# Cross-attention queries in another order: two tiles of the second sequence first, four of them between the first items

## Chip, cores and metric

One core of a Trainium2 chip runs the program. The metric is device time in microseconds (us) of one execution, the median of several runs. Before the change it is 2400.47 us (3 runs, 2398.32 to 2404.58).

## The reference

Two layers of an encoder run over two sequences, 512 and 256 tokens, 768 in all, width 1024, float32. Each layer has a mixer (windowed attention beside an mLSTM, then an output product), a memory cross attention, and a routed mixture of 16 experts, each followed by a layer norm of the scaled input plus the stage's output. The change touches only the cross attention:

```python
q = (x @ wq).reshape(B, S, 4, 256)
kv = mem @ wkv                        # 256 memory rows per sequence
k, v = kv[..., :1024], kv[..., 1024:] # 4 heads of 256
s = einsum('bqhd,bkhd->bhqk', q, k) / 16
p = softmax(s)
o = einsum('bhqk,bkhd->bqhd', p, v) @ wo
x = layer_norm(ALPHA * x + o)
```

## The kernel before

Every engine has its program written out by hand, in an order of its own; the engines meet at semaphores. PSUM is eight banks, each with a "filled" and a "drained" counter. A plan (`tile_plan`, L204) deals the tiles out to the banks in the order of its calls; `take` on TensorE (PE) waits until the bank's former tile is drained, `tile_filled` and `tile_drained` are the waits of the others.

**Products in three parts.** A float32 product is made of three products of split operands: high by high, high by low, low by high (`three`, L2061). For each 1 MB weight unit (1024 rows by 256 columns) ScalarE (ACT) copies the high part (`split`, L883, its copy is L894), and VectorE (DVE) subtracts to get the low part (`low_weights`, L1331, its subtraction is L1340). PE waits for the low part (`unit_ready`). Units sit in a ring of three slots. SyncE (SP) loads a unit when the last tile of the unit three places ahead of it in the list `UNITS` (L305) is filled. The order of the units is kv0 to kv7, wq0 to wq3, wx0 to wx2; the last unit, wx3, has a place of its own and is loaded in two transfers right behind wx2 (L671, L672).

**Cross attention, in time.** First PE makes keys and values from the eight kv units. x of the layer so far is transposed chunk by chunk (a chunk is 128 tokens; tiles `x2`, `turn_x2`, transposes at L2081): chunks 2 to 5 ahead of the last kv unit, chunks 0 and 1 behind it, because the low part of these two lies where the memory's high part was. For each transposed tile ACT copies the high part (L877) and DVE subtracts the low part and frees the bank (L1312).

Then come the queries (PE L2309 to L2323): for j = 0 to 7 (128 of the 1024 query columns each, two j to a wq unit) and for both sequences one tile `("qx", j, s)`. The tile of sequence 0 is 24 matmuls of 512 columns, that of sequence 1 is 24 of 256. PE waits for all six chunks of x2 before the first of them. ACT drains each tile (L1108 for sequence 0, L1111 for sequence 1), and behind every second j it splits the unit that is two places further on; DVE makes the low parts of wq2, wq3, wx0 and wx1 in this stretch (L1664), the last of them right before its first work on the items.

Then twelve items (chunk c, pair of heads hp; chunks 0 to 3 are sequence 0, so items 0 to 7). For item i:

- PE makes the scores, `sx` (8 matmuls, L2335), two items ahead;
- DVE takes the maximum (`cross_max`, L1672, L1673), ACT the exponentials with their sum (L1129), and DVE divides (`cross_norm`, L1679, L1682);
- PE transposes the probabilities, `px` (L2081), and ACT drains them (L1144).

Behind item 3 (and 7, and 11) PE multiplies the probabilities of two chunks by the values: four tiles `ox`, 32 matmuls, L2377. ACT and DVE split these into high and low parts. From item 4 on one half of the output product, `wx` (48 matmuls, L2065), follows each item. It needs units wx0 and wx1 for the left half, wx2 and wx3 for the right half.

The low part of x2 for sequence 0 lies where probabilities and their transposes will lie, so sequence 0's queries must be finished before the first item; the low part for sequence 1 lies elsewhere, under the place of wx3's high part.

The order on DVE around items 1 and 2 before the change, with the low parts of two units between the items:

```python
cross_max(0); cross_max(1)
for i in range(12):
    cross_norm(i)
    if i + 2 < 12: cross_max(i + 2)
    if i == 1: low_weights("wx2")
    if i == 2: low_weights("wx3")
    if i % 4 == 3: ...  # low parts of the four ox tiles
```

Of the kernel before, what the change touches and what calls it, by code (L numbers as in the profile page):

```python
# [14 lines left out]
ACT = mybir.ActivationFunctionType  # L15
# [126 lines left out]
QUARTERS = [[("km", 2 * q), ("km", 2 * q + 1)] for q in range(4)] + [[("vm", q, 0), ("vm", q, 1)] for q in range(4)]  # L142

ROUTER_PARTS = ((0, 4), (4, 1), (5, 1))
ROUTER_ORDER = ([("x3", 0, 0), ("x3", 0, 1), ("x3", 1, 0), ("x3", 1, 1), ("wx", 4, 0), ("x3", 2, 0), ("x3", 2, 1), ("rp", (0, 1)),
# [58 lines left out]
def tile_plan(layer, used):  # L204
# [60 lines left out]
    for c in range(2):  # L265
        for h in range(2):
            add(("x2", c, h), every)
    for j in range(KD):
        for s in range(2):
            add(("qx", j, s), every)  # L270
    add(("sx", 0), (0, 1, 2))
    add(("sx", 1), (0, 1, 2))
    for i in range(12):
        if i + 2 < 12:
            add(("sx", i + 2), (0, 1, 2))
        add(("px", i), (3, 4))
        if i % 4 == 3:
            for m in range(4):
                add(("ox", i // 4, m), (3, 4))
        if i >= 4:  # L280
            add(("wx", (i - 4) // 2, i % 2), (5, 6, 7))
# [17 lines left out]
for layer in range(DEPTH):  # L299
# [7 lines left out]
         + [(f"wo{q}", ("wo", q, NC - 1)) for q in range(4)] + [(f"kv{q}", QUARTERS[q][1]) for q in range(8)]  # L307
         + [(f"wq{q}", ("qx", 2 * q + 1, 1)) for q in range(4)]
         + [("wx0", ("wx", NC - 1, 0)), ("wx1", ("wx", NC - 1, 0)), ("wx2", ("wx", NC - 1, 1))])
# [12 lines left out]
def build_program(nc, x_prompt, x_sample, memory, w_kvg, w_in, gate_bias, conv_w, conv_b, attn_sink,  # L322
# [8 lines left out]
    with ExitStack() as ctx:  # L331
# [253 lines left out]
        def bank_of(key):  # L585
            return banks[TILES[now[0]][key][0]]
# [34 lines left out]
        with nc.Block() as block:  # L621
# [209 lines left out]
            def _(act):  # L831
                for l in range(DEPTH):
# [250 lines left out]
                    for q in range(8):  # L1083
# [4 lines left out]
                        for key in QUARTERS[q]:  # L1088
                            if key[0] == "km":
                                drain_copy(key, km[:, key[1], :], 512)  # L1090
                            else:
                                tile_filled(act, key)
                                nc.scalar.activation(vm[:, 2 * key[2]:2 * key[2] + 2, 256 * key[1]:256 * key[1] + 256],
                                                     bank_of(key)[:, :].rearrange("p (m n) -> p m n", m=2), ACT.Copy).then_inc(drain_sem(key), 1)
                                tile_drained(act, key)
                        split(UNITS[UNIT["kv0"] + q + 2][0])
                        if q == 1:
                            act.wait_ge(x_ready, 12 * l + NC)
                            load_ln(1, ln2_g, ln2_b)
                    for c in range(2):  # L1100
                        for h in range(2):
                            high_x(("x2", c, h), c, h)
                    for j in range(KD):
                        for s in range(2):
                            key = ("qx", j, s)
                            tile_filled(act, key)
                            if s == 0:
                                nc.scalar.activation(qx_seq[0][:, j, :, :], bank_of(key)[:, :].rearrange("p (g t) -> p g t", g=2),  # L1108
                                                     ACT.Copy).then_inc(drain_sem(key), 1)
                            else:  # L1110
                                nc.scalar.activation(qx_seq[1][:, j, :], bank_of(key)[:, 0:256], ACT.Copy).then_inc(drain_sem(key), 1)  # L1111
                            tile_drained(act, key)
                        if j % 2:
                            split(UNITS[UNIT["wq0"] + j // 2 + 2][0])
                    def cross_tail(cp):
# [5 lines left out]
                    for i in range(12):  # L1121
# [5 lines left out]
                        for h in range(2):  # L1127
# [6 lines left out]
                            else:  # L1134
                                last.then_inc(drain_sem(key), 1)
                                tile_drained(act, key)
                        if i:
                            c, hp = X_ITEMS[i - 1]
                            key = ("px", i - 1)
# [7 lines left out]
                            tile_drained(act, key)  # L1147
                        if i == 1:
                            split("wx2")
                        if i == 2:  # L1150
                            split("wx3")
                        if i in (7, 9, 11):
                            ln_scale(xl + (i - 7) // 2)
                        if i and (i - 1) % 4 == 3:
                            cross_tail((i - 1) // 4)
                    c, hp = X_ITEMS[11]
                    key = ("px", 11)
# [128 lines left out]
            def _(dve):  # L1286
                for l in range(DEPTH):
# [369 lines left out]
                    for q in range(8):  # L1657
                        if q == 7:
                            for c in range(2, NC):
                                low_x2(c)  # L1660
                        low_weights(UNITS[UNIT["kv0"] + q + 2][0])
                    for c in range(2):
# [362 lines left out]
            def _(pe):  # L2025
                for l in range(DEPTH):
# [277 lines left out]
                    for c in range(2):  # L2304
                        turn_x2(c)
                    for c in range(NC):
                        tile_drained(pe, ("x2", c, 0))
                        tile_drained(pe, ("x2", c, 1))
                    for j in range(KD):  # L2309
                        name = f"wq{j // 2}"  # L2310
                        unit_ready(name)
                        for s in range(2):
                            lo, n = BASE[s] * P, SEQS[s]
                            key = ("qx", j, s)
                            ps = take(key)
                            if s == 0:
                                out = ps[:, :].rearrange("p (g t) -> p g t", g=2)
                                tokens_of = (lambda k: x_hi[:, k, 0:512].rearrange("p (g t) -> p g t", g=2),
                                             lambda k: x2_lo_seq[0][:, k, :, :])
                            else:  # L2320
                                out = ps[:, 0:256]
                                tokens_of = lambda k: x_hi[:, k, 512:T], lambda k: x2_lo_seq[1][:, k, :]
                            done(three(out, columns(name, j % 2 * P, P), tokens_of), key)  # L2323
                    tile_drained(pe, ("qx", KD - 1, 0))
                    tile_drained(pe, ("qx", KD - 1, 1))

# [261 lines left out]
```

## Time and profile before

| | us |
|---|---|
| median of 3 runs | 2400.47 |
| lowest, highest run | 2398.32, 2404.58 |
| the profiled execution's own time | 2403.51 |
| its span (first to last instruction) | 2401.9 |
| PE busy in the span | 2219.4 |
| DVE busy | 1332.8 |
| ACT busy | 993.7 |
| mean granted clock of PE, as a share of full speed | 0.958 |

The profile is of one execution. Its durations sum up to the span, which is 1.6 us under the execution's own time; that time is 3.04 us over the median of the runs. A busy share is an average over stages with different limits; what a change in one stage is worth is read from the rows of that stage. In a row of the timeline the idle time in brackets is that of the engine before the instruction, with the instruction that ended it; "issue" there means that the profile shows no single releaser. Ends of matmuls are modelled, so that neighbours overlap by a fraction of a microsecond. Both layers run the stage once: the cross-attention queries begin at 591 us and at 1742 us of the span.

### The profile page before, as it was taken

The numbers are of one execution on the slowest core, as the hardware profiler recorded it, in microseconds if no ns is written. First come the engines' busy times: TensorE is split into PE (matmuls) and PEld (weight loads), VectorE is DVE, ScalarE is ACT, GpSimd is POOL, SyncE is SP. The second block draws the span as 40 slices with busy tenths as digits, with TensorE's granted clock in tenths as the row PEclk, the third lists the DMA queues.
The fourth block names the chain that finished last, engine by engine and source line by source line (L and its number), as shares of the span: only waits on it lengthen the run. The fifth ranks groups of instructions, "written<-read, shape, count | busy, mean of one in ns | idle before, by whom it ended". The sixth has DMA issues, their size and how long they took to land.

```text
span 2401.9 us, 35454 instructions
## 1 busy us (share of the span) xinstructions
PE 2219.4 (92%) x13292; PEld 1855.2 (77%) x13292; DVE 1332.8 (55%) x2101; ACT 993.7 (41%) x1648; POOL 195.0 (8%) x236
## 2 busy tenths in 40 slices
PE   8699998998989899999889989899898999999997
PEld 7678865988878677777687887598887876777773
DVE  2576367452154766666867636846314557656667
ACT  2355475123232345555235536622323223555553
POOL 0000011000000222000200000100000022200004
PEclk9899998999999899999989999999999989999999
DMA  4035121132110499999511112023210047999995
GB/s 151 36 127 193 36 88 43 64 106 71 53 40 31 171 338 373 377 376 373 202 54 36 36 36 89 15 78 104 87 53 36 27 151 290 369 380 376 378 370 207
DMA packets 78405, 385.65 MB, mean 161 GB/s; under 512 B 10456, under 2 KB 11848, under 8 KB 43464
## 3 DMA queue, kind: packets, MB, share of 16 engines
q1 hardware_dynamic: 55120, 327.83, 36.5%
q0 software_dynamic: 10096, 30.38, 3.5%
q10 hardware_dynamic: 13064, 25.75, 2.9%
q8 instruction: 82, 1.34, 0.2%
q14 instruction: 43, 0.35, 0.0%
HBM read 352.79 MB, written 46.07 MB: 166 GB/s over the span
## 4 chain that ended last, share of the span: by engine, by line
PE 77%; DVE 13%; ACT 6%; issue 2%; DMA 1%; POOL 0%; ACTq 0%; DVEq 0%; SPq 0%; POOLq 0%
PE bank L2065 39%; PE bank L2522 9%; PE bank L2496 8%; PE bank L2486 7%; PE bank L2205 2%; PE bank L2081 2%; PE bank L2377 2%; DVE weight_slots_parts L1340 1%; PE bank L2224 1%; PE bank L2195 1%; PE bank L2462 1%; ACT x_transposed L1035 1%; ACT weight_slots_parts L894 1%; PE bank L2416 1%; PE bank L2393 1%
## 5 line engine op out<-in xcount | busy, mean ns | idle before, releaser
L2065 PE MATMUL bank<-weight_slots_parts,x_transposed_parts 128*128 128x256 f32 x2496 | 470.8, 290 | 13.9 <-ACT mixer_region L958 13.9
L2065 PEld LDWEIGHTS bank<-weight_slots_parts,x_transposed_parts 128*128 128x128 f32 x2496 | 401.1, 198 | 15.3 <-ACT mixer_region L958 15.2
L1789 DVE TENSOR_TENSOR weight_slots_parts<-weight_slots,mixer_region_parts 128x2048 fp32r<-128x2048 f32 x140 | 325.1, 2342 | 84.7 <-ACT mixer_region_parts L1169 84.6
L1340 DVE TENSOR_TENSOR weight_slots_parts<-weight_slots,weight_slots_parts 128x2048 fp32r<-128x2048 f32 x58 | 132.9, 2292 | 300.4 <-ACT weight_slots_parts L894 299.9
L2065 PE MATMUL bank<-x_transposed_parts,weight_slots_parts 128*128 128x256 f32 (+1 forms) x1024 | 268.4, 350 | 23.1 <-issue 13.0
L1169 ACT ACTIVATE mixer_region_parts<-weight_slots 128x2048 fp32r<-128x2048 f32 x140 | 261.1, 1910 | 24.6 <-ACT x_transposed L1244 18.1
L2522 PE MATMUL bank<-weight_slots,x_transposed 128*128 128x512 f32 x560 | 246.4, 593 | 0.0
L2065 PEld LDWEIGHTS bank<-x_transposed_parts,weight_slots_parts 128*128 128x128 f32 x1024 | 184.8, 198 | 47.4 <-issue 14.4
L2496 PE MATMUL bank<-mixer_region_parts,x_transposed_parts 128*128 128x256 f32 x1120 | 207.7, 283 | 2.1 <-DVE weight_slots_parts L1789 2.0
L2486 PE MATMUL bank<-mixer_region_parts,x_transposed_parts 128*128 128x512 f32 x560 | 195.4, 420 | 6.8 <-DVE x_transposed_parts L1794 6.8
L2522 PEld LDWEIGHTS bank<-weight_slots,x_transposed 128*128 128x128 f32 x560 | 103.4, 190 | 117.9 <-issue 101.7
L2065 PE MATMUL bank<-weight_slots_parts,mixer_region_parts 128*128 128x256 f32 x1056 | 179.4, 288 | 4.8 <-DVE mixer_region_parts L1312 4.8
L2496 PEld LDWEIGHTS bank<-mixer_region_parts,x_transposed_parts 128*128 128x128 f32 x1120 | 176.9, 192 | 5.8 <-DVE weight_slots_parts L1789 4.7
L2065 PE MATMUL bank<-weight_slots_parts,x_parts 128*128 128x256 f32 x576 | 165.4, 287 | 0.0
L2496 PE MATMUL bank<-weight_slots_parts,x_transposed_parts 128*128 128x256 f32 x560 | 158.4, 283 | 0.0
L2065 PEld LDWEIGHTS bank<-weight_slots_parts,mixer_region_parts 128*128 128x128 f32 x1056 | 153.1, 198 | 5.4 <-DVE weight_slots_parts L1340 5.2
L2065 PE MATMUL bank<-mixer_region_parts,weight_slots_parts 128*128 128x512 f32 x512 | 139.0, 393 | 0.0
L2486 PEld LDWEIGHTS bank<-mixer_region_parts,x_transposed_parts 128*128 128x128 f32 x560 | 107.6, 192 | 37.0 <-issue 14.7
L894 ACT ACTIVATE weight_slots_parts<-weight_slots 128x2048 fp32r<-128x2048 f32 x58 | 111.1, 1915 | 53.8 <-DMA weight_slots<-in_wkv_mem 31.4
L2065 PEld LDWEIGHTS bank<-weight_slots_parts,x_parts 128*128 128x128 f32 x576 | 113.1, 196 | 0.0
L2065 PEld LDWEIGHTS bank<-mixer_region_parts,weight_slots_parts 128*128 128x128 f32 x512 | 97.2, 190 | 19.7
L2486 PE MATMUL bank<-weight_slots_parts,x_transposed_parts 128*128 128x512 f32 x280 | 111.4, 398 | 0.0
(308 smaller groups left out, 3616.3 us busy)
## 6 DMA issues: line engine op xcount, KB each, us to landing
weight_slots<-in_w_gate SPq DMA_DIRECT2D x70, 1024.0 KB, 7.4
weight_slots<-in_w_up SPq DMA_DIRECT2D x70, 1024.0 KB, 7.2
weight_slots<-in_w_down SPq DMA_DIRECT2D x70, 1024.0 KB, 8.3
weight_slots<-in_w_in SPq DMA_DIRECT2D x20, 1024.0 KB, 5.2
slots_y<-x_transposed ACTq DMA_DIRECT2D x66, 256.0 KB
weight_slots<-in_wkv_mem SPq DMA_DIRECT2D x16, 1024.0 KB, 4.9
slots_y<-in_consts SPq DMA_DIRECT2D x6, 2304.0 KB, 18.4
weight_slots<-in_w_out SPq DMA_DIRECT2D x8, 1024.0 KB, 4.9
```

Source lines behind the costliest of these rows:

```text
L894: nc.scalar.activation(half_hi(name), half_raw(name), ACT.Copy).then_inc(w_hi, 1)
L1035: nc.scalar.activation(dec[:, len(pairs) % 2, d, 0:(hi - lo) * P], rbc[:, d, lo * P:hi * P], ACT.Exp, scale=-1.0, bias=zn[:, col:col + 1]) ...
L1169: nc.scalar.activation(hi, raw, ACT.Copy).then_inc(moe.high_ready, 1)
L1340: v.tensor_tensor(half_lo(name), half_raw(name), half_hi(name).bitcast(F32), ALU.subtract).then_inc(w_lo, 1)
L1789: v.tensor_tensor(lo, raw, hi.bitcast(F32), ALU.subtract).then_inc(moe.low_ready, 1)
L2065: ins = pe.matmul(ps, lhs[i](k), rhs[j](k), start=k == 0 and a == 0, stop=k == ks - 1 and a == 2)
L2081: ins = pe.transpose(ps[:, k * P:(k + 1) * P], source(k), ident)
L2205: done(pe.matmul(ps[:, 0:nb * P], qT[hp, j, c * P:(c + 1) * P], kT[hp, k0 * P:(k0 + nb) * P], start=True, stop=True), key)
L2377: ins = pe.matmul(ps[:, jj * 256:(jj + 1) * 256], vm[:, SEQ_OF[2 * cp] * MC + k, j * P:(j + 1) * P], xpt[:, j // 2, k, :], start=(k == 0), ...
L2486: ins = pe.matmul(banks[2][:, :], x_[:, 4 * h + k, :], w_[:, k, :], start=h == 0 and k == 0 and a == 0, stop=h == 1 and k == 3 and a == 2)
L2496: ins = pe.matmul(banks[bank][:, 0:256], x_[:, k, :], w_[:, k, :], start=k == 0 and a == 0, stop=k == KD - 1 and a == 2)
L2522: ins = pe.matmul(banks[5 + h][:, :], hbT[:, k, :], parts[4 + h][0][:, k, :], start=(k == 0), stop=(k == 3))
```

## The change

The queries' tiles get an order list: the two tiles of sequence 1 that belong to unit wq0 come first, and wait for chunks 4 and 5 alone; chunks 0 to 3 are waited for ahead of (0, 0). Four tiles of sequence 1, (4, 1) to (7, 1), leave the stretch and are made between the first items: (4, 1) in item 0, (5, 1) in item 1, (6, 1) and (7, 1) in item 2, each behind the scores and ahead of the transposes of that item, in banks 5 to 7. ACT drains them between the exponentials of the next item and the drain of the transposes. With them the loads of wx1 (after (5, 1)) and of wx2 and wx3 (after (7, 1)) move back. The splits move: wq2 behind (1, 0), wq3 behind (3, 1), wx0 behind (5, 0), wx1 into item 3 of ACT and item 2 of DVE, wx2 and wx3 into item 4 of both. The high and low parts of chunks 0 and 1 go ahead of the split of wq1. Nothing is computed anew and nothing is left out.

The orders, the plan of banks and the list of units:

```diff
+QX_ORDER = [(0, 1), (1, 1), (0, 0), (1, 0), (2, 0), (2, 1), (3, 0), (3, 1), (4, 0), (5, 0), (6, 0), (7, 0)]
+LATER_QX = ((4,), (5,), (6, 7)) + 9 * ((),)
...
         if i + 2 < 12:
             add(("sx", i + 2), (0, 1, 2))
+        for j in LATER_QX[i]:
+            add(("qx", j, 1), (5, 6, 7))
...
-         + [(f"wq{q}", ("qx", 2 * q + 1, 1)) for q in range(4)]
+         + [(f"wq{q}", ("qx", 2 * q + 1, int(q > 0))) for q in range(4)]
```

On ScalarE:

```diff
+                        if q == 7:
+                            for c in range(2):
+                                for h in range(2):
+                                    high_x(("x2", c, h), c, h)
                         split(UNITS[UNIT["kv0"] + q + 2][0])
...
+                    for j, s in QX_ORDER:
+                        drain_qx(j, s)
+                        if (j, s) == (1, 0):
+                            split("wq2")
+                        if (j, s) == (3, 1):
+                            split("wq3")
+                        if (j, s) == (5, 0):
+                            split("wx0")
...
                         if i:
+                            for j in LATER_QX[i - 1]:
+                                drain_qx(j, 1)
                             c, hp = X_ITEMS[i - 1]
                             key = ("px", i - 1)
...
-                        if i == 1:
-                            split("wx2")
-                        if i == 2:
-                            split("wx3")
+                        if i == 3:
+                            split("wx1")
...
                             cross_tail((i - 1) // 4)
+                        if i == 4:
+                            split("wx2")
+                            split("wx3")
```

On VectorE:

```diff
                             for c in range(2, NC):
                                 low_x2(c)
+                            for c in range(2):
+                                low_x2(c)
                         low_weights(UNITS[UNIT["kv0"] + q + 2][0])
-                    for c in range(2):
-                        low_x2(c)
-                    for n in range(4):
-                        low_weights(UNITS[UNIT["wq0"] + n + 2][0])
+                    for name in ("wq2", "wq3", "wx0"):
+                        low_weights(name)
...
-                        if i == 1:
+                        if i == 2:
+                            low_weights("wx1")
+                        if i == 4:
                             low_weights("wx2")
-                        if i == 2:
                             low_weights("wx3")
```

On TensorE:

```diff
+                    for j, s in QX_ORDER:
+                        if (j, s) == QX_ORDER[0]:
+                            for c in (4, 5):
+                                tile_drained(pe, ("x2", c, 0))
+                                tile_drained(pe, ("x2", c, 1))
+                        if (j, s) == (0, 0):
+                            for c in range(4):
+                                tile_drained(pe, ("x2", c, 0))
+                                tile_drained(pe, ("x2", c, 1))
+                        cross_queries(j, s)
                     tile_drained(pe, ("qx", KD - 1, 0))
-                    tile_drained(pe, ("qx", KD - 1, 1))
...
                         if i + 2 < 12:
+                            if i + 2 == 8:
+                                tile_drained(pe, ("qx", KD - 1, 1))
                             cross_scores(i + 2)
+                        for j in LATER_QX[i]:
+                            cross_queries(j, 1)
                         pe.wait_ge(xp_ready, 12 * l + i + 1)
                         turn4(("px", i), lambda q: xp[:, i % 2, q * P:(q + 1) * P])
```

## Rows read from the trace of the kernel before

**Rows 1.** Page: busy time by engine; the chain that ended last, by engine

```profile
PE 2219.4 (92%) x13292; PEld 1855.2 (77%) x13292; DVE 1332.8 (55%) x2101; ACT 993.7 (41%) x1648; POOL 195.0 (8%) x236
...
PE 77%; DVE 13%; ACT 6%; issue 2%; DMA 1%; POOL 0%; ACTq 0%; DVEq 0%; SPq 0%; POOLq 0%
```

**Rows 2.** Timeline of PE, both layers: start us, us, engine, line, out<-in, count, [idle]

```profile
583.03 1.91 PE L2081 MATMUL bank<-constants,x 128*128 128x128 f32 x16
...
591.43 0.77 PE L2065 MATMUL bank<-x_transposed_parts,weight_slots_parts 128*128 128x512 f32 x1 [6.50 <-issue]
...
601.56 0.40 PE L2065 MATMUL bank<-mixer_region_parts,weight_slots_parts 128*128 128x512 f32 x1
...
609.90 0.40 PE L2065 MATMUL bank<-mixer_region_parts,weight_slots_parts 128*128 128x512 f32 x1
...
1733.83 1.91 PE L2081 MATMUL bank<-constants,x 128*128 128x128 f32 x16
...
1742.23 0.77 PE L2065 MATMUL bank<-x_transposed_parts,weight_slots_parts 128*128 128x512 f32 x1 [6.50 <-issue]
```

**Rows 3.** The chain that ended last, in order of time: start us, us, what

```profile
591.43 68.44 PE bank L2065 x384
...
740.30 5.73 PE bank L2065 x48
...
1742.23 69.82 PE bank L2065 x384
...
1832.39 7.27 PE bank L2377 x32
```

**Rows 4.** Timelines of DVE (three rows) and ACT (two), 565 to 592 us

```profile
568.27 2.29 DVE L1340 TENSOR_TENSOR weight_slots_parts<-weight_slots,weight_slots_parts 128x2048 fp32r<-128x2048 f32 x1 [9.22 <-ACT weight_slots_parts L894]
...
573.50 2.87 DVE L1312 TENSOR_TENSOR mixed_parts<-bank,x_transposed_parts 128x512 fp32r<-128x512 f32 x4
...
588.25 2.87 DVE L1312 TENSOR_TENSOR mixer_region_parts<-bank,x_transposed_parts 128x512 fp32r<-128x512 f32 x4
...
583.91 1.91 ACT L894 ACTIVATE weight_slots_parts<-weight_slots 128x2048 fp32r<-128x2048 f32 x1
...
585.86 2.49 ACT L877 ACTIVATE x_transposed_parts<-bank 128x512 fp32r<-128x512 f32 x4
```

**Rows 5.** Timeline of PE, items of the first layer; last row: second layer

```profile
660.45 5.42 PE L2335 MATMUL bank<-mixer_region 128*128 128x256 f32 x24 [0.58 <-issue]
...
678.77 0.66 PE L2081 MATMUL bank<-constants,mixer_region 128*128 128x128 f32 x4 [1.92 <-DVE mixer_region L1682]
...
680.22 8.78 PE L2377 MATMUL bank<-mixer_region,mixed 128*128 128x256 f32 x32 [0.79 <-issue]
...
691.43 0.65 PE L2081 MATMUL bank<-constants,mixer_region 128*128 128x128 f32 x4 [0.70 <-DVE mixer_region L1682]
...
1872.02 7.18 PE L2377 MATMUL bank<-mixer_region,mixed 128*128 128x256 f32 x32
```

**Rows 6.** Waits of PE, 580 to 700 us: us in total, times, longest

```profile
PE bank L2081 <- DVE mixer_region L1682: 6.7, 4, 2.1
```

**Rows 7.** Timelines of DVE (two rows) and ACT (one), items, first layer

```profile
664.72 0.69 DVE L1672 TENSOR_REDUCE small<-bank 128x2 f32<-128x512 f32 x1
...
667.18 0.62 DVE L1682 TENSOR_SCALAR mixer_region<-mixer_region,small 128x256 f32<-128x256 f32 x2
...
665.71 0.47 ACT L1129 ACTIVATE mixer_region<-bank,small 128x256 f32<-128x256 f32 x1 [3.42 <-DVE small L1673]
```

**Rows 8.** Busy by stretch, first layer: window, length, engines' busy us, PEclk, DMA

```profile
591.00:593.00 2.00, 1.57 (x4) 1.31 (x5) 0.12 (x1) 0.00 (x0) 0.00 (x0) 0.50 0.00 0
...
680.00:682.00 2.00, 1.78 (x4) 1.51 (x5) 0.00 (x0) 0.12 (x1) 0.00 (x0) 0.50 0.00 0
```

**Rows 9.** DMA issues, 560 to 760 us, then page: KB each, us to landing

```profile
weight_slots<-in_wo_mem SPq DMA_DIRECT2D x3, 1024.0 KB, 5.0
...
slots_y<-in_consts SPq DMA_DIRECT2D x6, 2304.0 KB, 18.4
```

More of the change, by code:

```diff
@@ L267, in tile_plan @@
             add(("x2", c, h), every)
-    for j in range(KD):
-        for s in range(2):
-            add(("qx", j, s), every)
+    for j, s in QX_ORDER:
+        add(("qx", j, s), every)
     add(("sx", 0), (0, 1, 2))
@@ L1099, in _, with drain_qx @@
                             load_ln(1, ln2_g, ln2_b)
-                    for c in range(2):
[L1101 to L1114, printed above, removed]
+                    def drain_qx(j, s):
+                        key = ("qx", j, s)
+                        tile_filled(act, key)
+                        if s == 0:
+                            nc.scalar.activation(qx_seq[0][:, j, :, :], bank_of(key)[:, :].rearrange("p (g t) -> p g t", g=2),
+                                                 ACT.Copy).then_inc(drain_sem(key), 1)
+                        else:
+                            nc.scalar.activation(qx_seq[1][:, j, :], bank_of(key)[:, 0:256], ACT.Copy).then_inc(drain_sem(key), 1)
+                        tile_drained(act, key)
+                    for j, s in QX_ORDER:
[6 more added lines that the diff above has]
+                            split("wx0")
                     def cross_tail(cp):
@@ L1660, in _ @@
                                 low_x2(c)
+                            for c in range(2):
+                                low_x2(c)
                         low_weights(UNITS[UNIT["kv0"] + q + 2][0])
-                    for c in range(2):
-                        low_x2(c)
-                    for n in range(4):
-                        low_weights(UNITS[UNIT["wq0"] + n + 2][0])
+                    for name in ("wq2", "wq3", "wx0"):
+                        low_weights(name)
                     def cross_max(i):
@@ L2305, in _, with cross_queries @@
                         turn_x2(c)
[L2306 to L2309, printed above, removed]
+                    def cross_queries(j, s):
                         name = f"wq{j // 2}"
                         unit_ready(name)
[L2312 to L2323, printed above, removed]
+                        lo, n = BASE[s] * P, SEQS[s]
+                        key = ("qx", j, s)
+                        ps = take(key)
+                        if s == 0:
+                            out = ps[:, :].rearrange("p (g t) -> p g t", g=2)
+                            tokens_of = (lambda k: x_hi[:, k, 0:512].rearrange("p (g t) -> p g t", g=2),
+                                         lambda k: x2_lo_seq[0][:, k, :, :])
+                        else:
+                            out = ps[:, 0:256]
+                            tokens_of = lambda k: x_hi[:, k, 512:T], lambda k: x2_lo_seq[1][:, k, :]
+                        done(three(out, columns(name, j % 2 * P, P), tokens_of), key)
@@ new lines, in _ @@
+                    for j, s in QX_ORDER:
+                        if (j, s) == QX_ORDER[0]:
[7 more added lines that the diff above has]
+                        cross_queries(j, s)
```

## The prediction

> **What bounds the kernel now.** I read the page first: PE is busy for 2219.4 of 2401.9 us and holds 77% of the chain that ended last, DVE 13% and ACT 6% [rows 1]. So time can come off in two ways: PE's own work gets cheaper, or a stretch goes away in which PE waits. The change removes no matmul; it can only fill waits. I therefore went to PE's timeline around the queries and looked for the idle time in brackets. There are two places in each layer.
>
> Place A lies between the transposes of chunks 0 and 1 and the first query tile. The transposes end at 583.03 + 1.91 = 584.94 us, the first query matmul starts at 591.43; in the second layer it is 1735.74 and 1742.23 [rows 2]. Both gaps are 6.49 us. The timeline says "issue", that is, no single releaser, but the timelines of DVE and ACT show what was late: ACT first splits wq1 (1.91 us from 583.91), then copies the four high parts (2.49 us); DVE first makes wq1's low part and comes to the four low parts of chunks 0 and 1 only at 588.25, ending at 591.1 [rows 4].
>
> Place B is the first four items. There PE does little and waits for max, exponential and norm in a ring of three engines: three waits of about 2 us. The group of PE's waits has 6.7 us in four waits [rows 6], of which the 0.70 of item 4 lies behind the stretch [rows 5], so 6.0 us in the items 0 to 3. From the last query matmul (591.43 + 68.44 = 659.87 [rows 3]) to the first ox at 680.22 [rows 5] it is 20.35 us; in the second layer, 1812.05 to 1832.39, it is 20.34 [rows 3].
>
> **Prices.** A pair of query tiles takes 609.90 - 601.56 = 8.34 us at full clock [rows 2]. 48 matmuls of 256 columns take 5.73 us [rows 3], so a tile of sequence 1 (24 of them) costs 2.87 and one of sequence 0 the rest, 5.47. Scores of an item: 5.42 / 3 = 1.81 [rows 5]. Four transposes: 1.91 / 4 = 0.48 [rows 2]. A split costs 1.91 on ACT, a low part 2.29 on DVE, ACT's drain of 512 columns 2.49 / 4 = 0.62 [rows 4].
>
> **Part A, the two tiles ahead.** They need chunks 4 and 5, whose low parts are done at 573.50 + 2.87 = 576.4, and unit wq0, done at 570.6 [rows 4]. Banks rotate through eight, so the tile takes one drained long before. They can start at 584.94 and run to 584.94 + 2 x 2.87 = 590.7. In their cover ACT copies chunks 0 and 1 from 583.9 to 586.4, now ahead of the split, and DVE follows 0.7 us behind, to 587.1: 3.6 us to spare before (0, 0). What is moved back is wq1: split to 588.3, low part to 590.6; it is needed behind (1, 0), at 590.7 + 2 x 5.47 = 601.6. So the gap of 6.49 goes, in both layers.
>
> A second gain belongs to it. The stretch of 384 query matmuls took 68.44 us in the first layer and 69.82 in the second [rows 3]; eight pairs at full clock are 8 x 8.34 = 66.72. The 1.72 and 3.10 us too much lie at the start, where the granted clock is 0.50, the 1.2 GHz level, right behind the idle gap [rows 8]. With no gap I take them as regained. A: 6.49 + 1.72 + 6.49 + 3.10 = 17.8 us. The low end is the gaps alone, 13.0, if the clock is low at some other start instead.
>
> The other moves in this stretch cost nothing while their cover holds. The load of wq3 is issued at the end of (1, 0), 601.6, instead of behind (1, 1) as before, takes 5 us like its neighbours [rows 9], is split behind (3, 1) (at 618.7) and has its low part at 623; (6, 0) needs it at 629. wq2 and wx0 have more room. Without that cover PE would stand for the rest of such a chain, up to 4.2 us each.
>
> **Part B, the four tiles between the items.** I count from the first scores. Before them PE waits for the drain of (7, 0), a 512-column one, so 0.8 us instead of 0.58 [rows 5]. Scores 0 to 2 end at 5.4, (4, 1) at 8.3. The probabilities of item 0 are ready before 6: scores 1.8, max about 0.9, exponentials 1.3, the second max, norm 0.85, each with its short waits [rows 7]. So px 0 runs without a wait, to 8.8; scores 3 to 10.6, (5, 1) to 13.5, px 1 to 13.9, scores 4 to 15.7, (6, 1) and (7, 1) to 21.5, px 2 to 22.0. On ACT the drains of these tiles stand ahead of the drain of px and the next exponentials, but these have been wanted only since the same moment, so nothing is late by them.
>
> Then comes what is late next. On DVE the low part of wx1 stands ahead of the norm of item 3, and on ACT its split stands behind the drain of px 2. So: drain to 22.7, split to 24.7, low part to 27.0, norm to 27.9, px 3 to 28.5, and the 0.79 us of waiting for its drain [rows 5]: ox starts at 29.4. PE meanwhile has only the scores of item 5, done at 23.8: a **new stall of 4.1 us**. From the last tile of the stretch to ox it is 0.8 + 29.4 = 30.2, of which 4 x 2.87 = 11.5 is query work that left the stretch ahead. Net 18.7 against 20.35: 1.65 us gained per layer, 3.3 in both.
>
> The trace of before has no such interleaving, so I bound it. At best every wait goes: 6.0 less 0.2, about 5.8 per layer. At worst the three old waits stay and the split and low part of wx1 (4.2) come on top: 4.4 lost per layer. I keep 1.65, since each step of the chain has its own row; both ends go into the range. The first ox took 8.78 us in the first layer, at a clock of 0.50 [rows 5, 8], and 7.27 in the second [rows 3], against 7.18 for an undisturbed one [rows 5]. I take it as unchanged in sum, 1.6 us either way.
>
> The splits of wx2 and wx3 behind ox: ACT ends them about 4.8 us after ox, DVE's low parts end at about 8, then the norm of item 5 at about 8.9. PE reaches px 5 after px 4 (691.43, which is 2.43 behind ox [rows 5]), one half-product of 5.73 and scores of 1.81: at 10.4. Covered by 1.5 us; without it PE would wait for the difference, not more than 4.5 us. On SP the loads of wx1, wx2 and wx3 now wait for deferred tiles; behind them are only stores of x, which wait for the next layer norm anyway. POOL is not touched.
>
> **Sum.** 17.8 + 3.3 = 21.1 us off the profiled execution's 2403.51 gives 2382.4. That execution is 3.04 above the median of the runs shown, 2400.47; with the same offset the forecast is **2379 us**, 0.9% faster. What follows the stage has the same order and moves up as a whole.
>
> **Rivals.**
>
> *The clock gives part back.* The new stall leaves PE with 0.66 us of work in some 5 us just before ox, and the first layer's ox shows what that can do: 8.78 us [rows 5, 8]. If both layers' ox start at 1.2 GHz, the second loses 1.6: 2381. If the 4.8 us of clock in A turn up again at another start as well, 2386. Against it: the second layer had the same waits and lost hardly anything [rows 3]. The Trainium skill, in "TensorE: Matmul & The Clock Gate", section "HAM oscillation — how this bites in real kernels", says that bursts of matmuls parted by waits can each start cold; by that rule this rival's time holds, and the trace agrees in one layer of two. 0.22.
>
> *The stall is not there.* If item 3's norm is not held up by wx1, PE never waits and each layer gains 4.2 more: 2371. The written order on DVE speaks against it. 0.06.
>
> *It doesn't do what it says.* The two tiles find another wait (a bank, wq0, a count on DVE) and gap A stays. Then only B is left, 2397, no change that can be told. Rows 4 speak against it. 0.06.
>
> *Slower: wx1 comes late.* Its load used to be issued while the stretch ran; now it waits for (5, 1), at 13.5 on the clock of part B, and ACT, DVE and PE's item 3 all stand behind it. Landing after 5.0 us [rows 9] leaves 4.2 to spare. Slower by 7.2 us needs 14.1 us of delay in each layer, a landing of 23 us; at 25 it is 2411. The slowest in the page, transfers of 2304 KB, have 18.4 [rows 9]. 0.04.
>
> **How the numbers follow.** The forecast has 0.62. A measurement of this kernel can tell about 0.3%, 7.2 us, from no change. Faster by more than that are the forecast, the clock rival and the missing stall: 0.90. Within it: 0.06. Slower: 0.04. The range goes from the best of B with A and a full-clock ox (17.8 + 11.6 + 1.6 = 31.0, 2370) to A's gaps alone with nothing from B (13.0, 2388).
>
> **What would show it.** Right: in PE's timeline the first query matmuls follow the transposes without a gap, in both layers, and the first has 256 columns; the stretch's clock is 1.00; the waits for the norm in items 0 to 2 are gone and one of about 4 us stands ahead of px 3, with DVE's L1340 just before the norm; ox starts about 10 us earlier in the first layer and 11 in the second. Wrong: an idle time of over 1 us ahead of the first query tile; PE waiting at `unit_ready` for a wq unit, or for wx1 with DVE waiting for ACT and ACT for a load; a wait ahead of the second wx half for wx3.

## The result and the profile after

The changed kernel takes 2378.57 us (median of 5 runs, 2371.72 to 2382.29); beside it the kernel before took 2401.76 us (5 runs, 2398.32 to 2406.8). The ratio is 0.9902, with a 95% interval from 0.9885 to 0.992: 23 us faster. The forecast was 2379.

The first thing to look for was gap A. PE's timeline of the changed kernel, both layers (start us, us, engine, line, operation, out<-in, count, idle time in brackets):

```profile
580.97 1.91 PE L2096 MATMUL bank<-constants,x 128*128 128x128 f32 x16
582.63 0.36 PE L2080 MATMUL bank<-x_transposed_parts,weight_slots_parts 128*128 128x256 f32 x1
...
1718.04 1.91 PE L2096 MATMUL bank<-constants,x 128*128 128x128 f32 x16
1719.71 0.36 PE L2080 MATMUL bank<-x_transposed_parts,weight_slots_parts 128*128 128x256 f32 x1
```

Against [rows 2], no bracket is left: a query tile of 256 columns follows the transposes at once, in both layers. The busy table by stretch (window, length, busy us of PE, PEld, DVE, ACT and POOL, PEclk, DMA share, GB/s) shows what became of the clock:

```profile
584.00:639.00 55.00, 53.98 (x280) 46.08 (x278) 10.55 (x6) 14.33 (x17) 0.00 (x0) 1.00 0.14 49
...
667.00:669.00 2.00, 1.21 (x5) 0.88 (x4) 0.46 (x2) 0.60 (x1) 0.00 (x0) 0.67 0.11 43
...
1805.00:1809.00 4.00, 4.00 (x13) 3.31 (x14) 0.00 (x0) 0.60 (x1) 0.00 (x0) 0.66 0.00 0
```

The stretch that began at 0.50 [rows 8] now runs at 1.00, the 2.4 GHz level, throughout. The last two rows are the first ox of either layer: each begins partly at 1.2 GHz.

The second thing was the new stall. PE's waits in the first layer's stage, 570 to 700 us (us in total, times, longest):

```profile
PE bank L2096 <- DVE mixer_region L1696: 4.9, 2, 4.2
PE bank L2356 <- ACT mixer_region L1112: 1.0, 1, 1.0
```

The three waits of 2 us are gone [rows 6], and one of 4.2 stands in their place. The chain that ended last, in order of time, says what it consists of:

```profile
582.88 55.11 PE bank L2080 x288
...
638.99 5.45 PE bank L2356 x24
644.44 2.86 PE bank L2080 x24
...
654.50 5.76 PE bank L2080 x48
...
660.78 0.61 ACT mixer_region L1157
661.41 1.92 ACT weight_slots_parts L897
...
663.42 2.30 DVE weight_slots_parts L1354
...
666.62 0.66 PE bank L2096 x4
667.28 0.79 issue
668.07 8.76 PE bank L2402 x32
...
1719.95 55.11 PE bank L2080 x288
...
1804.88 8.68 PE bank L2402 x32
```

Read it downwards: the scores, the deferred query tiles (the first and the last stand here, 24 and 48 matmuls), ACT's drain of item 2's transposes, then ACT's split of wx1 and DVE's low part of it, and only then the norm, the transposes of item 3 and ox. Below 660 us the chain leaves PE, and that is the stall.

To see where the time went I divided every trace at the same five points of a layer: the end of the transposes of chunks 0 and 1, the first scores, the first and the last ox matmul, and the first matmul of the experts. The last of these stretches holds the last halves of the output product, the layer norm, the router and the gather; it is called the router stretch below. All numbers are us, from first and last instructions of the lines named; a cell is layer 1 / layer 2. The half-clock time is (1 - mean granted clock) x 2 x length, the part of the stretch at 1.2 GHz. Starts are read to 0.1 us and the clock to two decimals, so a cell can be off by 0.1 us and a half-clock time by 0.8.

| kernel | transposes to scores | scores to ox | ox to last ox | router stretch | of it at half clock |
|---|---|---|---|---|---|
| before | 75.5 / 76.9 | 19.8 / 19.8 | 86.0 / 84.5 | 72.4 / 72.1 | 15.9 / 15.9 |
| changed | 56.1 / 55.8 | 29.1 / 29.1 | 85.9 / 85.9 | 72.9 / 72.9 | 17.5 / 17.5 |

Of the first column's fall, 11.5 us in each layer are the four tiles that come back in the second column. The four stretches of both layers together come down from 507.0 to 487.7 us, by 19.3. The two profiled executions stand further apart (spans of 2401.9 and 2369.4 us), but the changed one is the fastest of its five runs, and the other 13 us lie in places the change doesn't touch: 2.1 ahead of the first layer's stretches, 4.1 between the layers' stretches, 7.2 behind the second's. Of the last, 5.2 lie between the last expert matmul and the end of the span, where 40.2 us became 35.0, while a second profile of the same changed kernel (below) had 39.7 there.

### The profile page after: what moved, and what is told of

It is laid out like the page before. It is cut to its first block, busy times and chain, and to the rows that moved or that the text cites. A ratio compares the mean times of both kernels' runs of the same rounds, so it can differ in the third digit from the quotient of the medians.

```text
span 2369.4 us, 35472 instructions
## 1 busy us (share of the span) xinstructions
PE 2208.0 (93%) x13292; PEld 1850.0 (78%) x13292; DVE 1323.9 (56%) x2101; ACT 992.5 (42%) x1648; POOL 198.4 (8%) x236
## 4 chain that ended last, share of the span: by engine, by line
PE 81%; DVE 11%; ACT 5%; issue 2%; DMA 1%; DVEq 0%; POOL 0%; ACTq 0%; SPq 0%
PE bank L2080 40%; PE bank L2547 10%; PE bank L2521 9%; PE bank L2511 8%; PE bank L2220 2%; PE bank L2096 2%; PE bank L2402 2%; PE bank L2239 1%; PE bank L2356 1%; PE bank L2210 1%; PE bank L2487 1%; DVE mixer_region L1561 1%; PE bank L2441 1%; DVE weight_slots_parts L1354 1%; ACT weight_slots_parts L897 1%
## 5 line engine op out<-in xcount | busy, mean ns | idle before, releaser
L2080 PE MATMUL bank<-weight_slots_parts,x_transposed_parts 128*128 128x256 f32 x2496 | 472.6, 291 | 13.9 <-ACT mixer_region L961 13.9
L2080 PEld LDWEIGHTS bank<-weight_slots_parts,x_transposed_parts 128*128 128x128 f32 x2496 | 402.6, 198 | 15.3 <-ACT mixer_region L961 15.2
L1804 DVE TENSOR_TENSOR weight_slots_parts<-weight_slots,mixer_region_parts 128x2048 fp32r<-128x2048 f32 x140 | 321.5, 2315 | 85.9 <-ACT mixer_region_parts L1183 85.8
L2080 PE MATMUL bank<-x_transposed_parts,weight_slots_parts 128*128 128x512 f32 (+1 forms) x1024 | 264.6, 345 | 11.8 <-DVE mixer_region L1468 11.8
L2080 PEld LDWEIGHTS bank<-x_transposed_parts,weight_slots_parts 128*128 128x128 f32 x1024 | 181.1, 194 | 34.4 <-DVE mixer_region L1468 12.2
L2080 PE MATMUL bank<-weight_slots_parts,mixer_region_parts 128*128 128x256 f32 x1056 | 179.8, 289 | 4.8 <-DVE mixer_region_parts L1326 4.8
L2080 PE MATMUL bank<-weight_slots_parts,x_parts 128*128 128x256 f32 x576 | 166.4, 289 | 0.0
L2080 PEld LDWEIGHTS bank<-weight_slots_parts,mixer_region_parts 128*128 128x128 f32 x1056 | 153.4, 198 | 5.4 <-DVE weight_slots_parts L1354 5.2
L2080 PE MATMUL bank<-mixer_region_parts,weight_slots_parts 128*128 128x512 f32 x512 | 137.3, 389 | 0.0
L2511 PEld LDWEIGHTS bank<-mixer_region_parts,x_transposed_parts 128*128 128x128 f32 x560 | 106.7, 191 | 35.1 <-issue 13.1
L897 ACT ACTIVATE weight_slots_parts<-weight_slots 128x2048 fp32r<-128x2048 f32 x58 | 111.0, 1914 | 53.7 <-DMA weight_slots<-in_wkv_mem 31.5
L2080 PEld LDWEIGHTS bank<-weight_slots_parts,x_parts 128*128 128x128 f32 x576 | 113.8, 198 | 0.0
L2080 PEld LDWEIGHTS bank<-mixer_region_parts,weight_slots_parts 128*128 128x128 f32 x512 | 96.0, 188 | 19.6
## 6 DMA issues: line engine op xcount, KB each, us to landing
slots_y<-in_consts SPq DMA_DIRECT2D x6, 2304.0 KB, 17.8
```

Of the source, the lines that this page charges most:

```text
L897: nc.scalar.activation(half_hi(name), half_raw(name), ACT.Copy).then_inc(w_hi, 1)
L1804: v.tensor_tensor(lo, raw, hi.bitcast(F32), ALU.subtract).then_inc(moe.low_ready, 1)
L2080: ins = pe.matmul(ps, lhs[i](k), rhs[j](k), start=k == 0 and a == 0, stop=k == ks - 1 and a == 2)
L2511: ins = pe.matmul(banks[2][:, :], x_[:, 4 * h + k, :], w_[:, k, :], start=h == 0 and k == 0 and a == 0, stop=h == 1 and k == 3 and a == 2)
```

## The experiments

Ten runs were made: eight new kernels, the changed kernel once more and one of the eight once more. Each is compared with the kernel before on the same chip (2401.51, 2399.79 and 2400.44 us in the three groups).

**One part alone.** The first keeps the two tiles ahead and leaves (4, 1) to (7, 1) in the stretch, with wx1 to wx3 split where they were; the second keeps the four deferred tiles and the old start.

```diff
...
-LATER_QX = ((4,), (5,), (6, 7)) + 9 * ((),)
+LATER_QX = 12 * ((),)
...
```

> Only the two tiles ahead; the four tiles go back into the stretch and the splits of wx1 to wx3 to their old places. Theory (the gap before the queries and the slow clock behind it carry nearly all): 6.5 us of waiting and 1.7 to 3.1 us of slow clock go in each layer, 17.8 us in both, so about 2384 against 2401.8 of the kernel before (ratio 0.9926), only 2 to 4 us behind the changed kernel; in the profile no wait ahead of the first query tile, 20.3 us from the last query tile to ox as before. Rival (the tiles between the items carry a good part, the three old waits of 6 us per layer): about 2390, halfway between the two kernels.

```diff
...
-QX_ORDER = [(0, 1), (1, 1), (0, 0), (1, 0), (2, 0), ...
+QX_ORDER = [(0, 0), (0, 1), (1, 0), (1, 1), (2, 0), ...
...
```

> Only the four tiles between the items; the queries start in the old order, behind all six chunks. Theory: the waits of the items 0 to 2 go, but a stall of 4.2 us ahead of px 3 comes in their place, so 1.7 to 2 us per layer are gained and up to 1.6 us per layer are lost to a slow clock in ox: 2398 to 2402, no change that can be told (ratio 0.998 to 1.000). Rival: about 2390 (ratio 0.995), the waits of the items gone. In both the 6.5 us ahead of the queries stay and the first query matmuls run at a granted clock of 0.5.

The first: 2387.45 us, ratio 0.9934 (0.9916 to 0.9952). Its waits in the first layer, 570 to 700 us:

```profile
PE bank L2096 <- DVE mixer_region L1697: 6.7, 4, 2.1
```

That is [rows 6] unchanged. Transposes to scores took 67.3 / 67.2, so 8.2 and 9.7 us less than before, 17.9 in both layers. By the ratio the kernel gained 16 us, between 12 and 20 by the interval; the medians lie 14 apart. The interval holds both of the figures that were to be told apart, so the time alone decides nothing; the stretch speaks for the gap and the slow start together. Its chain, both layers, has the 384 matmuls at the full-clock price:

```profile
584.13 66.68 PE bank L2080 x384
...
1724.09 66.68 PE bank L2080 x384
```

The second: 2405.49 us, ratio 1.0019 (1.0007 to 1.0032): part B alone makes the kernel slower, by 2 to 8 us, which neither reading had forecast. Its waits, 580 to 700 us:

```profile
PE bank L2079 <- issue: 6.5, 1, 6.5
PE bank L2095 <- DVE mixer_region L1695: 4.9, 2, 4.2
```

The gap is back, the stall is there, and scores to ox took 29.1 / 29.5, which is 2.2 / 1.8 us better than before once the 11.5 us of moved work are set off. In the one profile it was lost to the clock, most of it in the second layer: the router stretch there was 77.2 us, 27.8 of it at 1.2 GHz, against 72.1 and 15.9 before, and ox to last ox 86.7 against 84.5. So the parts don't add: by the ratios, -16 (12 to 20) and +5 (2 to 8) would be -11, together they gave -23 (19 to 28).

**The stall, taken away and made longer.** To remove it, wx1 is split between the drains of (6, 1) and (7, 1), and its low part comes behind the norm of item 3:

```diff
                                 drain_qx(j, 1)
+                                if j == 6:
+                                    split("wx1")
...
-                        if i == 3:
-                            split("wx1")
...
                         cross_norm(i)
+                        if i == 3:
+                            low_weights("wx1")
...
-                        if i == 2:
-                            low_weights("wx1")
```

> The changed kernel with wx1 moved: ACT splits it between the drains of (6, 1) and (7, 1), DVE makes its low part behind the norm of item 3 instead of ahead of it. Theory (the stall of 4.2 us ahead of px 3 is the split and the low part of wx1 in front of the norm): px 3 follows the scores of item 5 without a wait, ox starts about 4.5 us earlier in each layer, and if the stall is also why ox runs at half the clock, ox falls from 8.7 to 7.1 us: 9 to 12 us off the changed kernel's 2378.6, so 2366 to 2370. Rival (the stall is the ring of exponentials and norms itself): no change against 2378.6 and a wait of about 4 us ahead of px 3 with another releaser.

To make it longer, the load of wx1 waits for (7, 1) in place of (5, 1):

```diff
-         + [(f"wq{q}", ("qx", 2 * q + 1, int(q > 0))) for q in range(4)]
+         + [(f"wq{q}", ("qx", (1, 3, 7, 7)[q], int(q > 0))) for q in range(4)]
```

> The changed kernel with the load of wx1 issued only when (7, 1) is filled, beside that of wx2, instead of at (5, 1). Theory of the late unit (the prediction's rival on the slower side, spare time of about 4 us): the load is issued 8 us later, at about 21.3 on the clock of the items, lands 5 to 7 us later, and the split waits for it from 22.4 on: the stall ahead of px 3 grows from 4.2 to 8 to 10 us, 8 to 12 us slower than the changed kernel, 2387 to 2391. Rival (the load is hidden anyway): 2379.

The late load gave 2393.31 us, ratio 0.9958 (0.9943 to 0.9972). Its chain, first layer, at the same place:

```profile
655.24 5.76 PE bank L2080 x48
...
661.02 4.80 DMA weight_slots<-in_wo_mem
...
665.90 1.92 ACT weight_slots_parts L897
...
667.91 2.30 DVE weight_slots_parts L1354
```

A transfer of 4.8 us now stands ahead of split and low part, the wait for item 3's norm is 8.0 us, and scores to ox is 33.3 / 33.5, so 4.2 and 4.4 more than the changed kernel. wx1 is what PE stands for. The time lies 2 us above the forecast of this run. Against the changed kernel it is 15 us more by the medians and 13 by the ratios, not 8.6: the router stretch went to 75.6 / 75.5 and the ox stretch to 87.0 / 86.9.

Without the stall it was 2379.05 us, ratio 0.9889 (0.9868 to 0.991): my 2366 to 2370 was missed. The chain, first layer:

```profile
661.82 1.73 PE bank L2356 x8
663.55 0.44 PE bank L2096 x4
663.99 0.79 issue
664.78 7.27 PE bank L2402 x32
```

The stall is gone, ox starts 24.7 / 24.9 us behind the scores and takes 7.27 us at full clock: 4.4 and 4.2 us came off here, 1.4 in each ox stretch. All of it went back in the router stretch, 78.8 / 78.7 us in place of 72.9, 29.9 / 31.5 of it at half clock in place of 17.5.

**Does that belong to the order of the work or to the one execution?** Both kernels once more, unchanged:

> The changed kernel a second time, beside the other three of this set. It tells what one profile of it is worth. Theory (TensorE's clock makes single executions of one kernel differ, in the router's stretch from the last ox to the first expert product above all): 2378 again within 3 us, but a stretch from ox to the expert product that differs from the 72.9 us of the first profile by some us, with the time at half clock (17.5 us there) moving with it. Rival (the stretch is fixed for a kernel): 72.9 us again in both layers.

> The kernel of e3 a second time. There ox started 4.4 us earlier and ran at full clock, but the router's stretch took 78.7 us instead of 72.9, with about 30 us at half clock instead of 17.5. Theory (chance of that execution): the stretch comes out nearer 73 to 76 us and the median at 2370 to 2376. Rival (it belongs to this order of the work): 78 to 79 us again in both layers and a median of 2379.

The changed kernel: 2380.04 us, 0.9914 (0.9894 to 0.9934), router stretch 72.7 / 73.0, half-clock time 17.4 / 17.5. Without the stall: 2375.95 us, 0.9888 (0.9866 to 0.9911), router stretch 78.8 / 76.0, half-clock time 29.9 / 24.3. In the changed kernel all four stretches agree within 0.3 us, as the rival said; without the stall three of four are at 78.7 or 78.8. So between these two kernels the loss belongs mostly to the order. It does not follow that a stall spares the router stretch: part B alone, with the same wait of 4.2 us in both layers, had 17.5 and 27.8 us at half clock there, and part A alone, without it, 22.6 and 13.0. Without the stall the median was 0.5 us above the changed kernel's the first time and 4.1 below it the second, with runs of one kernel spread over 10 to 16 us: no difference that these runs can show.

The chains say where in the router stretch it is lost. First the changed kernel, then the one without the stall (second profile), first layer:

```profile
763.16 3.48 PE bank L2418 x32
766.64 7.33 PE bank L2080 x48
...
778.47 1.93 PE bank L2418 x16
780.40 7.35 PE bank L2080 x48
```

```profile
760.46 4.37 PE bank L2418 x32
764.84 8.03 PE bank L2080 x48
...
777.36 3.57 PE bank L2418 x16
780.92 8.47 PE bank L2080 x48
```

L2080 x48 is a half of the output product, 5.73 us at full clock [rows 3]; L2418 is the router's scores, matmuls of 16 columns. Behind each block of these the half-product is slow, in both kernels; without the stall the clock falls sooner, inside the block itself (4.37 against 3.48, 3.57 against 1.93), and the half-product gets more of it. Neither kernel has a wait in this place that the other lacks.

**Holding the clock up.** Ahead of each chunk's router scores come four more matmuls of 384 columns, whose result nobody reads (the trace counts each as two, and the 8 of a chunk's router scores as 16):

```diff
+                        for _ in range(4):
+                            pe.matmul(bank_of(("rl", part))[:, 128:512], ident, cst[:, 128:512], start=True, stop=True)
                         for h in range(2):
                             tile_drained(pe, ("x3", c, h))
```

> The changed kernel with four matmuls of 384 columns added ahead of the router's logits of each chunk, into columns of the logits' bank that nobody reads; they add work and change no result. Theory (the clock falls in the router because the logits are matmuls of 16 columns with waits of 1 to 2 us between): the half-clock time from ox to the expert product falls from 17.5 us to under 10 and the stretch gets 1 to 4 us shorter per layer, although 24 matmuls of about 0.33 us, 8 us, are added per layer. Rival (the added matmuls are not covered by the waits): the stretch gets 3 to 8 us longer, about 2385 to 2394.

> The kernel of e3 with the same added matmuls ahead of the logits; they change no result. Theory (the 4.4 us per layer that e3 gained ahead of ox were given back as half clock in the router): with the clock held up the stretch from ox to the expert product comes out as in e7, and the median lies about 9 us below e7's. Rival (something else than the clock holds the router's end): the same median as e7.

With the filler the changed kernel took 2395.03 us, 0.9981 (0.997 to 0.9993); the one without the stall 2385.29, 0.9934 (0.9915 to 0.9954). The half-clock time fell to 4.8 / 9.6 in the changed kernel, as the theory said, and to 13.1 / 6.4 us without the stall. In the first of the two the chain reads:

```profile
766.44 2.58 PE bank L2416 x8
769.02 1.69 PE bank L2420 x16
770.71 2.68 PE bank L2416 x8
773.39 1.69 PE bank L2420 x16
775.08 5.83 PE bank L2080 x48
```

The half-product is back at 5.83. But the filler itself (L2416) is on the chain, 2.6 us a time where 1.3 had been counted on, so the stretch took 79.4 / 80.2. It got longer, as the rival said, and the median lies 1 us above the rival's range. What the pair shows: with the same filler in both, removing the stall brought 9.7 us between the medians, as forecast (about 9), and no run of the one overlaps a run of the other. By the profiles 8.9 of them lie between scores and ox (29.1 / 29.1 against 24.6 / 24.7) and 2.8 in the ox stretches (85.8 / 86.0 against 84.5 / 84.5), less 1.9 in the router stretches (79.4 / 80.2 against 82.1 / 79.4). In the plain pair the clock of the router stretch took them back. At half clock half of the time is lost: by that estimate the half-clock times above the changed kernel's, 12.4, 14.0, 12.5 and 6.8 us over the two profiles, come to 6.2, 7.0, 6.2 and 3.4 us, and the stretches grew by 5.9, 5.8, 6.1 and 3.0.

**The router's scores in another place.** The last pair moves the router scores of chunk 1 (16 matmuls in the trace) behind the half-product, ahead of chunk 2's, in the changed kernel and in the one without the stall:

```diff
-... ("x3", 2, 0), ("x3", 2, 1), ("rp", (0, 1)),
+... ("x3", 2, 0), ("x3", 2, 1), ("rp", (0,)),
...
-                            for c in range(c0 if key[1] else 2, c0 + n):
+                            for c in range(c0 if key[1] else 1, c0 + n):
```

> The changed kernel with the first router scores in another place: those of chunk 1 (16 matmuls of 16 columns) move from behind those of chunk 0 to ahead of those of chunk 2, so the block of 32 that stands ahead of the right-hand half-product of item 10 becomes 16, and the 1.94 us wait for the transposes of chunk 3 gets 16 matmuls in its cover. Theory (the clock in this stretch falls behind the long block of 16-column matmuls): the half-product behind it takes 5.8 us in place of 7.33, and the wait falls from 1.94 to under 0.3, so 3.2 to 3.5 us off each layer, 6.5 to 7 us off the kernel. Rival (the stretch loses its clock once or twice wherever the block stands): only the wait goes, or is taken back too, 0 to 4 us off, and the half-clock time of the stretch stays at 17 us.

> The same move of chunk 1's router scores in the kernel whose stall ahead of item 3's transposes is gone. Theory: half-clock time of the router stretch falls from 30 us to about that of the changed kernel or less, the half-product behind the block takes 5.8 in place of 8.03, the wait of 1.94 goes, so 4 us or more off each layer against that kernel: 2366 to 2369, which would be the fastest of all. Rival: the half-clock time stays near 30 us and the time within 4 us of 2376.

2375.86 us, 0.9882 (0.9859 to 0.9905), and 2375.77 us, 0.9882 (0.986 to 0.9905). PE's timeline of the second, with the half-products between:

```profile
760.64 1.86 PE L2418 MATMUL bank<-router_weights,x_transposed 128*128 128x16 f32 x16
...
769.04 6.74 PE L2418 MATMUL bank<-router_weights,x_transposed 128*128 128x16 f32 x48
```

and from its chain:

```profile
762.50 5.84 PE bank L2080 x48
...
775.78 7.91 PE bank L2080 x48
```

Behind 16 score matmuls the half-product takes 5.84 us, where it took 8.03 behind 32; the wait for chunk 3's transposes is gone from between the blocks. But the fall has moved to the block of 48 (6.74 us; three blocks of 16 at 1.69 would be 5.1) and to the half-product behind it. The router stretches are 72.3 / 69.6 and 74.9 / 75.2, half-clock time 20.2 / 13.9 and 22.5 / 27.1. Without the stall that is 3.9 / 3.5 less than the 78.8 / 78.7, nearly the 4 us forecast, though the half-clock time fell less than the theory said; yet the median stayed: 2375.77 against 2375.95. With the stall the stretch lost 0.6 / 3.3 where 3.2 to 3.5 were forecast, and the median came down by 3 to 4 us. For the time the rival was right in both. These two are the lowest medians with the 2375.95, and all overlap with the changed kernel's runs; no version here beats it by an amount that can be told.

## Why the prediction was right

- **Gap A** (6.49 us in each layer and 1.72 + 3.10 us of slow clock, 17.8 in all): right. The part alone took 17.9 us off the stretch. In the changed kernel it is 75.5 - 56.1 - 11.5 = 7.9 and 76.9 - 55.8 - 11.5 = 9.6, 17.5, with the longer drain ahead of the scores (waits of 1.0 and 0.7 us on PE, forecast 0.8) already in it.
- **The covers in this stretch** held: the changed kernel's table of waits above has no wait for wq1, wq2, wq3 or wx0.
- **The stall**: forecast 4.1 us ahead of item 3's transposes, by wx1's split and low part, and ox 29.4 us behind the scores; measured 4.21 and 29.1. The order of the rows is the one worked out in part B. The late load made it 3.8 us longer, with a transfer of 4.8 us ahead of the split on the chain, and the other place for the split took it away: shown, not argued.
- **Net of part B** (1.65 us gained per layer): scores to ox gained 19.8 + 11.5 - 29.1 = 2.2 per layer; counted from the last query tile, as the prediction does, it is 1.8 and 2.0. The saving is real where it was looked for, but it is not what part B is worth to the kernel's time: alone B cost 5 us (2 to 8), and beside A it brought 8 by the ratios, with some 6 either way, which holds the sum's 3.3 but doesn't show them. The clock behind the stage decides, and the sum has no term for it.
- **The clock rival** (0.22, 2381 us): its mechanism happened in its smaller half. Both layers' first ox took 8.7 us, so the second lost the 1.4 us that the first had lost before; the sum's "unchanged" was wrong by that. The rule that the prediction cites from the Trainium skill, in "TensorE: Matmul & The Clock Gate", section "HAM oscillation — how this bites in real kernels", that bursts parted by waits can start cold, agrees with the trace here: a first ox of 8.76 and 8.68 us behind the stall, 7.27 without it. The larger half, the 4.8 us of A turning up elsewhere, didn't show in the stage: the router stretch grew by 0.5 and 0.8 us. Forecast and this rival lie 2 us apart, and the median, 2378.57, can't choose between them. What the prediction held against the rival was misread: the second layer of before did not get by without a low clock. In its items the clock fell one item sooner, ahead of ox, and the slower work hid in the wait for item 3's norm, which was 0.23 us in place of the first layer's 1.92 [rows 5]. PE's timeline and the busy table of before:

```profile
1830.94 0.66 PE L2081 MATMUL bank<-constants,mixer_region 128*128 128x128 f32 x4 [0.23 <-DVE mixer_region L1682]
...
1812.05:1832.39 20.34, 14.70 (x64) 11.80 (x65) 15.33 (x28) 14.37 (x29) 0.00 (x0) 0.92 0.28 104
```

- **wx2 and wx3** were forecast to be covered by 1.5 us. DVE's timeline of the changed kernel:

```profile
684.00 0.96 DVE L1350 TENSOR_TENSOR scratch_parts<-scratch,mixed_parts 128x768 fp32r<-128x768 f32 x1
...
685.20 0.62 DVE L1696 TENSOR_SCALAR mixer_region<-mixer_region,small 128x256 f32<-128x256 f32 x2
```

  The norm of item 5 ends at 685.82; PE comes to that item's transposes at 687.38 on the chain. Covered by 1.6.
- **The slower rival** (wx1's load late): not here. In the chain of the changed kernel ACT's split at 661.41 follows the drain before it at once, so the load had landed; the late-load kernel shows the same mechanism where it does decide.
- **The sum**, 21.1: the stage gave 17.5 + 4.4 = 21.9, less 1.3 for ox and 1.3 for the router stretch: 19.3 in the two profiles. Between the medians it is 23.2, and the interval of the ratio, 19 to 28 us, holds all of these. That the median lies within 0.5 us of 2379 is luck: the terms were off by more than that in both directions.
- **One rival of mine was wrong in a way that matters**: "the stall is not there" was given 2371 us, 8.4 less than the forecast. The kernel without the stall made that case, and it came to 2379.05 and 2375.95. Its working took the rest of the layer as moving up unchanged; the clock in the router stretch made it otherwise.

## What to carry to other kernels

Cost each moved step from the row of its own duration and lay the three engines' orders side by side: the 4.2 us stall and its cause could be read off the profile of before. Before a local gain is booked, compare the granted clock of the stretches behind it: here 4.4 us of a wait came off in each layer and came back some 90 us later, in a stretch with more time at 1.2 GHz. Test the parts of a change alone and together before one is dropped or praised: here one alone gave -16 us, the other alone +5, and both together -23.

## What the runs showed that I had not expected

In the router stretch the granted clock falls within and behind a block of router scores (32 matmuls of 16 columns), though PE is busy by its records, in which the ends of matmuls are modelled. The busy table of the kernel without the stall, second profile, first layer:

```profile
753.80:760.40 6.60, 6.60 (x59) 6.60 (x57) 2.73 (x3) 1.39 (x3) 0.00 (x0) 1.00 0.20 82
760.40:764.80 4.40, 4.40 (x34) 4.40 (x32) 0.00 (x0) 0.92 (x2) 0.00 (x0) 0.78 0.02 4
764.80:772.60 7.80, 7.80 (x49) 7.80 (x49) 0.00 (x0) 0.00 (x0) 0.00 (x0) 0.69 0.00 0
```

PE is busy for the whole of all three, and the mean clock goes from 1.00 to 0.78 in the 32 router-score matmuls and 0.69 in the half-product behind them. The Trainium skill, in "TensorE: Matmul & The Clock Gate", section "HAM oscillation — how this bites in real kernels", speaks of waits between bursts of matmuls; this place has no wait.

The second surprise is that two orders which differ only around a stall of 4 us have different half-clock time some 90 us later (17.5 us in four of four stretches with it, against 29.9, 31.5, 29.9 and 24.3 without). It is not the stall by itself: the kernel before has 15.9 without it, and part B alone 27.8 in its second layer with it. What sets this time is open. The half-clock times and the fillers show that the clock is what takes the gain back; no run here shows what carries the state from the one place to the other.
